# One seven-slot recurrent run per channel group, with its products and the modulation on VectorE, in an eight-core trunk layer

**Trace summary.** How to read it: one execution, slowest core, us unless ns; L and a number is a source line. 1 busy time by engine, 2 the same in 40 slices (tenths; PEclk the granted TensorE clock), 3 DMA queues, 4 the chain that set the end, 5 groups by cost and what they waited for, 6 DMA issues and landing times.

```text
span 996.2 us, 11240 instructions; the slowest of 8 cores (985.1 to 996.2 us)
## 1 busy us (share of the span) xinstructions
PE 878.1 (88%) x4232; PEld 724.3 (73%) x4232; DVE 601.2 (60%) x916; ACT 305.0 (31%) x407; POOL 163.5 (16%) x165
## 2 busy tenths in 40 slices
PE   2996999979989969979999998895785989999993
PEld 1752688768667758858698876793575989999992
DVE  3442899897799898666589697699635330000002
ACT  4432532212323222235355252526274010000001
POOL 0000000000000000013732544633853000000000
PEclk9996999989799979977888898997897999999997
DMA  8458326337246245797245531171222656777763
GB/s 228 160 187 274 107 84 216 105 126 245 79 138 198 89 147 153 224 271 257 64 127 148 190 96 53 54 212 74 80 97 85 200 182 192 228 230 220 229 212 28
DMA packets 53378, 156.63 MB, mean 157 GB/s; under 512 B 5862, under 2 KB 16571, under 8 KB 52428
## 3 DMA queue, kind: packets, MB, share of 16 engines
q1 hardware_dynamic: 41020, 136.11, 45.6%
q0 software_dynamic: 2448, 10.36, 2.8%
q10 hardware_dynamic: 9856, 9.44, 2.8%
HBM read 137.35 MB, written 18.53 MB: 156 GB/s over the span
## 4 chain that ended last, share of the span: by engine, by line
PE 51%; DVE 29%; DMA 5%; ACT 4%; issue 4%; POOL 4%; DVEq 1%; SPq 0%; POOLq 0%; ACTq 0%
PE ps L975 16%; PE ps L1086 5%; PE ps L824 4%; PE ps L825 4%; PE ps L826 4%; PE ps L947 4%; DVE t_b L1591 4%; DVE temps L180 2%; POOL i_b L814 2%; DVE temps L1521 2%; PE ps L883 2%; PE ps L871 2%; PE ps L864 2%; DVE temps L1522 2%; DMA raw<-in_weights 2%
## 5 line engine op out<-in xcount | busy, mean ns | idle before, releaser
L975 PE MATMUL ps<-h,raw 128*128 128x171 f32 x704 | 108.0, 311 | 2.8 <-DVE h L1624 2.8
L824 PE MATMUL ps<-h_hi,w_hi 128*128 128x512 f32 x256 | 105.2, 411 | 2.7 <-DVE w_lo L1461 1.6
L975 PEld LDWEIGHTS ps<-h,raw 128*128 128x128 f32 x704 | 105.1, 192 | 3.5 <-issue 3.0
L825 PE MATMUL ps<-h_lo,w_hi 128*128 128x512 f32 x256 | 103.3, 403 | 0.0
L826 PE MATMUL ps<-h_hi,w_lo 128*128 128x512 f32 x256 | 102.9, 402 | 0.0
L975 PE MATMUL ps<-h_own,raw 128*128 128x171 f32 (+1 forms) x576 | 97.7, 338 | 4.0 <-DMA raw<-in_weights 2.5
L975 PEld LDWEIGHTS ps<-h_own,raw 128*128 128x128 f32 x576 | 96.5, 213 | 6.1 <-issue 3.1
L1639 DVE TENSOR_TENSOR acts<-acts,ps 128x171 f32<-128x171 f32 x22 | 7.3, 333 | 138.9 <-PE ps L975 138.9
L1010 PE MATMUL ps<-ab,fwd 128*128 128x256 f32 x256 | 67.7, 431 | 12.7 <-DVEq L1557 8.5
L1010 PEld LDWEIGHTS ps<-ab,fwd 128*128 128x128 f32 x256 | 55.4, 219 | 24.5 <-DVEq L1557 9.3
L1206 ACT ACTIVATE kst<-ps 128x512 f32<-128x512 f32 (+1 forms) x40 | 22.2, 555 | 156.4 <-PE ps L947 151.1
(11 more groups left out here) (223 smaller groups left out, 1523.9 us busy)
## 6 DMA issues: line engine op xcount, KB each, us to landing
raw<-in_weights SPq DMA_DIRECT2D x194, 512.0 KB, 4.7
k_in<-scratch_k_s SPq DMA_DIRECT2D x36, 256.0 KB, 5.1
scratch_u_s<-u_out POOLq DMA_DIRECT2D x16, 512.0 KB, 3.8
scratch_k_s<-kst ACTq DMA_DIRECT2D x32, 256.0 KB, 3.7
x_tok<-in_x SPq DMA_DIRECT2D x8, 512.0 KB, 14.3
u_in<-scratch_u_s SPq DMA_DIRECT2D x8, 512.0 KB, 5.4
xr<-scratch_u_s SPq DMA_DIRECT2D x8, 512.0 KB, 4.9
decay<-in_decay SPq DMA_DIRECT2D x2, 1024.0 KB, 11.9
```

Of the source, the lines that this page charges most:

```text
L824: mm(out, w_pair[0], x_pair[0], start=first, stop=False)
L825: mm(out, w_pair[0], x_pair[1], start=False, stop=False)
L975: ins = mm(ring.place(u)[:, 0:width], w_at(k), x_at(k), start=k == 0, stop=k == count - 1)
```

**Timings so far.**

| | before |
|---|---|
| time, median of 3 (lowest to highest) | 997.49 us (997.1 to 1006.53) |
| profiled execution: its own time, its span | 998.02 us, 996.2 us (cores 985.1 to 996.2) |
| busy: PE, DVE, ACT, POOL | 878.1, 601.2, 305.0, 163.5 us |
| gate products of the recurrence, L1043 | 60.9 us busy, 128 instructions |
| chain that ended last: PE, DVE, DMA, ACT, POOL | 51%, 29%, 5%, 4%, 4% |
| x_tok loads in the opening, 8 of 512 KB | 14.3 us to landing |
| xr loads, 8 of 512 KB | 4.9 us to landing |
| moved by DMA, mean rate | 156.63 MB, 157 GB/s |

**Task.**

```python
def rglru_scan(x, w_r, b_r, w_i, b_i, lam, h0, reverse, reset):
    r = sigmoid(einsum('blnc,ncd->blnd', xb, w_r) + b_r)      # 8 blocks of 128 channels
    i = sigmoid(einsum('blnc,ncd->blnd', xb, w_i) + b_i)
    a = exp(-RG_C * r * softplus(-lam))
    mult = sqrt(-expm1(2.0 * log_a))                          # 1.0 at the first step if reset
    A, Bc = associative_scan(_lin_combine, (a, mult * (i * x)), axis=1, reverse=reverse)
    h = Bc + A * h0[:, None, :]
    return h, final

def trunk_layer(x, mod, rg_h0, reset, lp):
    sh1, sc1, g1, sh2, sc2, g2 = split(mod, 6)                # mod = silu(c) @ w_ada + b_ada
    h = rmsnorm(x, n1) * (1 + sc1) + sh1
    u_hy, u_fn, u_rx, u_ry, u_g = split(h @ w_in, SPLITS)
    y_a = hyena_branch(u_hy, ...) @ w_a                       # two long convolutions by FFT
    y_b = fnet_branch(u_fn) @ w_b
    xr = depthwise_conv(u_rx, rcw, rcb, 2, 1)
    h_f, s_f = rglru_scan(xr, ..., h0[:, 0], False, reset)
    h_b, s_b = rglru_scan(xr, ..., h0[:, 1], True, reset)
    y_c = ((h_f + h_b) * gelu(u_ry)) @ w_c
    x = x + g1 * ((ga * y_a + gb * y_b + gc * y_c) @ w_o)
    x = x + g2 * (swiglu(rmsnorm(x, n2) * (1 + sc2) + sh2))
```

**Modification.** The two directions of 1024 tokens each become one run of 7 slots of 171 tokens (1197 tokens). A core computes the forward direction up to its own tokens and the backward direction down to them; a slot belongs to one direction, by core, and has its own gate matrices, biases and decay. ScalarE lays the run out in SBUF by a reversed copy and a second copy of 171 tokens (`lay_stream`), from two loads of the same block. The direction's start inside the run is set by a zero in `a` and a term in `i`. All of GpSimd's arithmetic moves to VectorE, in wider pieces for the spectra's products; the evictions of `inv` move from VectorE to ScalarE. The first 16 modulation tiles, which TensorE multiplied, are multiplied on VectorE as the other 32 are. `PH2` keeps its order. Gate matrices, `x_new` and `xr` are loaded from GpSimd's queue, with one buffer each (`xr` had two). The small PSUM ring has four banks instead of three.

```diff
+SLOTS = 7
+RUN = SLOTS * OWN
+PAIRS = -(-SLOTS // 2)
...
-        r_b, i_b, a_b, t_b = ([sb(mixers, f"{x}_b{d}", [P, L]) for d in range(2)] for x in "riat")
-        xr = [sb(mixers, f"xr{s}", [P, L]) for s in range(2)]
-        r_mats = sb(mixers, "r_mats", [P, 4, P])
+        r_b, i_b, a_b, t_b = (sb(mixers, f"{x}_b", [P, RUN]) for x in "riat")
+        xr, x_new = sb(mixers, "xr", [P, 2 * L + 2]), sb(mixers, "x_new", [P, L])
+        r_mats = sb(mixers, "r_mats", [P, 2 * SLOTS, P])
...
-        SMALL = Ring(sem, "small", ps[4:7], small_order)
+        SMALL = Ring(sem, "small", ps[4:8], small_order)
...
+            sp.dma_start(c_row[:], dr["c_row"]).then_inc(c_in, 16)    # now ahead of vec and the tokens
...
 # GpSimd: the spectra's products, i_b*xr, i_b*t_b and the edge columns go; its queue loads
+            for n in range(KD):
+                if n:
+                    pool.wait_ge(stream_made, n)
+                pool.dma_start(x_new[:], dr["u_s"][8 + n]).then_inc(xnew_in, 16)
+                if n:
+                    pool.wait_ge(*A.done_at(("gate", n - 1, 1, PAIRS - 1)))
+                pool.dma_start(r_mats[:], dr["r_mats"][n]).then_inc(mats_in, 16)
+                if n:
+                    pool.wait_ge(xr_used, n)
+                pool.dma_start(xr[:, 0:L], dr["u_s"][8 + n]).then_inc(xr_in, 16)
...
 # TensorE, rgG
-                    for w in GATE_ORDER:
-                        for t in range(2):
+                    pe.wait_ge(stream_made, i + 1)
+                    for w in range(2):
+                        for t in range(PAIRS):
...
+                            for k in range(2 * t, min(2 * t + 2, SLOTS)):
+                                ins = mm(A.place(u)[:, k % 2 * OWN:(k % 2 + 1) * OWN], r_mats[:, 2 * k + w, :],
+                                         xr[:, k * OWN:(k + 1) * OWN], start=True, stop=True)
+                            ins.then_inc(A.done_sem(u), 1)
...
 # ScalarE
+            def lay_stream(n):
+                act.wait_ge(xr_in, 16 * (n + 1))
+                act.wait_ge(xnew_in, 16 * (n + 1))
...
+                own(fn(xr[:, bass.ds(turn, L)], x_new[:, ::-1], ACT.Copy))
+                own(fn(xr[:, bass.ds(head, OWN)], x_new[:, bass.ds(head, OWN)], ACT.Copy))
+                act.sem_inc(stream_made, 1)
...
+                if kind == "rgT" and i + 1 < KD:
+                    lay_stream(i + 1)
...
+                            act.wait_ge(m2_made if w == 0 else rg_done, i)    # rgG, sigmoids by slot
...
                 if kind == "rgE":
+                    for k in range(SLOTS):
+                        own.add(fn(a_b[:, at], r_b[:, at], ACT.Exp, scale=sp_neg[:, col:col + 1]))
+                    for k in range(SLOTS):
+                        own.add(fn(t_b[:, at], r_b[:, at], ACT.Tanh, scale=sp_pos[:, col:col + 1]))
+                    own.settle()
+                    fn(r_b[:], a_b[:], ACT.Square).then_inc(a_made, 1)
...
+                if kind == "inv":                                   # was VectorE's
+                    for f in BIN_ORDER:
+                        B.filled(act, u)
+                        fn(ab[:, row:row + parts, :].rearrange("p a c -> p (a c)"), B.place(u)[:, 0:parts * HC], ACT.Copy).then_inc(B.free_sem(u), 1)
...
 # VectorE
-                if kind == "ada" and i:
+                if kind == "ada":
...
 # multiply(): once per pair of bins
+                    own.loose(tt(spec[:, first:last_row + 1:4, :], temps[:, 0:2 * n:2, :], temps[:, 5:4 + 2 * n:2, :],
+                                 ALU.subtract))
+                    own(tt(spec[:, first + 1:last_row + 2:4, :], temps[:, 1:2 * n:2, :], temps[:, 4:3 + 2 * n:2, :],
+                           ALU.add))
...
                 if kind == "rgM":
-                    for d in range(2):
-                        dve.wait_ge(a_made, 2 * i + d + 1)
-                        stt(t_b[d][:], r_b[d][:], 1.0, t_b[d][:], ALU.add, ALU.mult).then_inc(m2_made, 1)
+                    for t in range(PAIRS):
+                        A.taken(dve, ("gate", i, 1, t))
+                    own(tt(i_b[:], i_b[:], xr[:, 0:RUN], ALU.mult))
+                    dve.sem_inc(xr_used, 1)
+                    dve.wait_ge(a_made, i + 1)
+                    stt(t_b[:], r_b[:], 1.0, t_b[:], ALU.add, ALU.mult).then_inc(m2_made, 1)
+                if kind == "rgT":
+                    dve.wait_ge(mroot_made, i + 1)
...
+                    own(tt(i_b[:], i_b[:], t_b[:], ALU.mult))
...
                 if kind == "rgS":
-                    for d in range(2):
...
+                    own(nc.vector.tensor_tensor_scan(t_b[:], a_b[:], i_b[:], vec[:, col:col + 1], ALU.mult, ALU.add))
```

More of the change, by code:

```diff
@@ L406, in ring_orders @@
 def ring_orders():
-    small, wide, mods, a, b = [("f", 0, 0), ("f", 0, 1)], [], [], [], []
+    small, wide, a, b = [("f", 0, 0), ("f", 0, 1)], [], [], []
     for kind, i, *rest in PH1:
@@ L431, in ring_orders @@
         if kind == "rgG":
-            a += [("gate", i, w, t) for w in GATE_ORDER for t in range(2)]
+            a += [("gate", i, w, t) for w in range(2) for t in range(PAIRS)]
         if kind == "tr":
@@ L444, in ring_orders @@
     a += [x for x in FFN if x[0] != "dn"] + [("n3", 0)]
-    return small, wide, opening, mods, a, b
+    return small, wide, opening, a, b
 def build_program(nc, dr):
@@ L465, in build_program @@
         eps = sb(ctx, "eps", [P, 1])
-        sp_pos = sb(ctx, "sp_pos", [P, 2 * KD])
-        sp_neg = sb(ctx, "sp_neg", [P, 2 * KD])
-        start_at = sb(ctx, "start_at", [P, 3], I32)
+        sp_pos = sb(ctx, "sp_pos", [P, SLOTS * KD])
+        sp_neg = sb(ctx, "sp_neg", [P, SLOTS * KD])
+        start_at = sb(ctx, "start_at", [P, 6], I32)
         fwd = sb(ctx, "fwd", [P, 3 * BINS + len(TURNED), P])
@@ L576, in build_program @@
         u_loaded = [sem(f"u_loaded{s}") for s in range(2)]
-        xr_in, mats_in = [sem(f"xr_in{s}") for s in range(2)], sem("mats_in")
+        xr_in, xnew_in, mats_in, xr_used = sem("xr_in"), sem("xnew_in"), sem("mats_in"), sem("xr_used")
+        stream_made, pad_set = sem("stream_made"), sem("pad_set")
         bias_in = sem("bias_in")
@@ L645, in build_program, with product_parts @@
         WIDE_AT = {u: i for i, u in enumerate(wide_order)}
-        def product_parts(at):
-            n = 4 * (at % 3)
-            return temps[:, n:n + 2, :], temps[:, n + 2:n + 4, :]
+        at_pair = {f: 0 if f in (0, 4, 8, 1, 5) else 1 for f in range(BINS)}
+        def product_parts(f):
+            n = 2 * at_pair[f]
+            return temps[:, n:n + 2, :], temps[:, n + 4:n + 6, :]
         block = ctx.enter_context(nc.Block())
@@ L686, in _ @@
                     stream_to(TILE["fn" if kind == "fp" else kind, i] + 1)
-                if kind == "modc" and i == 0:
-                    sp.dma_start(c_row[:], dr["c_row"]).then_inc(c_in, 16)
+                if kind == "gs":
                     sp.dma_start(fn_ch[:], dr["fn_ch"]).then_inc(fn_in, 16)
@@ L780, in _ @@
             SMALL.all_taken(pool)
-            MOD.all_taken(pool)
             pool.sem_inc(first_over, 1)
[L784 to L796, removed]
-                    for d in range(2):
-                        for t in range(2):
[L799 to L802, removed]
-                    for d in range(2):
[L804 to L814, removed]
+            for n in range(KD):
[8 more added lines that the diff above has]
+                pool.dma_start(xr[:, 0:L], dr["u_s"][8 + n]).then_inc(xr_in, 16)
         @block.tensor
@@ L895, in _ @@
                         ins.then_inc(SMALL.done_sem(u), 1)
[L896 to L920, removed]
                 if kind == "nrm":
@@ L1097, in _ @@
             own = Chain(act, act_step)
+            act.wait_ge(start_in, 16)
+            turn = act.value_load(start_at[0:1, 3:4], min_val=0, max_val=L + 2)
+            head = act.value_load(start_at[0:1, 4:5], min_val=0, max_val=L - OWN)
             def softplus_part(part):
@@ L1156, in _ @@
                     fn(tap_sq[:], taps[:, rest[0], :, :], ACT.Square).then_inc(tapsq_made, 1)
-                if kind == "modc":
-                    u = ("ada", i)
-                    MOD.filled(act, u)
-                    fn(mrow[:], MOD.place(u), ACT.Copy).then_inc(MOD.free_sem(u), 1)
-                if kind == "fy":
-                    act.wait_ge(c_in, 16)
-                    fn(c_row[:], c_row[:], ACT.Silu).then_inc(crow_set, 1)
                 if kind == "gs":
+                    for k in range(CH, KD):
+                        OPEN.taken(act, ("G", k))
                     act.wait_ge(mod_made, 1)
@@ L1236, in _ @@
                     fn(g_o[:, i, :], A.place(item)[:, 0:OWN], ACT.Sigmoid).then_inc(A.free_sem(item), 1)
+                if kind == "rgG" and i == 0:
+                    lay_stream(0)
+                if kind == "rgT" and i + 1 < KD:
+                    lay_stream(i + 1)
                 if kind == "rgG":
-                    for w in GATE_ORDER:
```

(112 more changed lines are left out.)

88 lines of the change are left out of this document (22 added, 66 removed).

**After the run.** Change in run time: +1.9%.

The changed kernel takes 1018.41 us (median of 10, 1012.87 to 1101.15) against 997.51 us before (median of 10). The ratio is 1.0186, with a 95% interval of 1.0150 to 1.0222: about 19 us slower. Disturbed executions, in which one die runs at a lower clock, are left out of all ratios; for the same reason the last experiment's stretches are read on cores 0 to 3 alone.

The account below looks back on a forecast made before the run. Between 411 and 769 us the chain of waits was taken to run mostly over VectorE and what it waits for. Costs of +9, +16, +4, +4 and gains of -5, -6, -8, -8 summed to +6 us: 1003 us, range 980 to 1020.

Parts of the forecast that it names:

- trap: Second list: `inv` stands ahead of `rgE` on ScalarE, so exp, tanh and square wait for the last eviction; +16 us.
- The inverse evictions: Moved to ScalarE: exp, tanh, square delayed, and `rgM`, root, `rgT` ahead of `ibf`; 8 us in each of two places, +16.
- The spectra's products: Second list: GpSimd's products cost VectorE about 25 us, against 15.6 us of waits for GpSimd that go; +9 us.
- set-off: At the spectra's products: 15.6 us of waits for GpSimd that go, counted against about 25 us of added VectorE work.
- a gain elsewhere: Stalls on spectra loads behind the recurrent loads in one queue, with slower scans beside GpSimd, go; -8 us together.
- The loads at the head of the second list: Start of the second list: larger gate matrices and the block's second copy load the DMA engines; +4 us.
- the gate products: TensorE, second list: they shrink from 60.9 to about 34 us, a third of it on the path; -8 us.
- VectorE's waits for GpSimd ahead of the two first scans: Before the first scans: the wait for GpSimd's last product is taken away; -5 us.
- The opening: Start of the kernel: 512 KB more is loaded ahead of the tokens; +4 us.
- What is taken away: Gains: wait before first scans -5, lone group's cycle -6, gate products -8, spectra load stalls and slower scans -8 us.
- the cycle of the group that runs alone: Second list, from sigmoid to sigmoid: 24.1 us becomes about 18; -6 us.
- The strongest rival: GpSimd's 13.2 and 15.6 us waits vanish, TensorE fills inverse delays with projections: 978 us; chance 0.27 of over 1% faster.

Follow-up runs that it names:

- the last experiment: The kernel before the change with only the evictions of inv moved to ScalarE, ahead of rgE in its order: 1017.80 us, ratio 1.0135.

**Why the prediction was right, and which of its terms were too small.**

It said 1003 us, slower with a chance of 0.43, range 980 to 1020; the kernel took 1018.41, ratio 1.0186 (1.0150 to 1.0222). Its direction and its trap hold: moving the inverse evictions to ScalarE puts exp, tanh and square behind them. The sum of +6 us is a third of the measured +19 to +21, and by itself it would have meant a change of under 1%; that the time lies in the range, 1.6 us below its upper end, owes as much to the width of the range as to the sum.

**The cause.** The kernel became slower because two moves, the inverse evictions to ScalarE and the spectra's products to VectorE, each cost about as much as the whole slowdown, while the rest of the change is a gain that pays for only one of them. With the inverse evictions alone back on VectorE the changed kernel took 998.63 us (-20), with the spectra's products alone back on GpSimd 994.14 (-24), with both 976.25: 2.6% faster than before (ratio 0.9736, 0.9618 to 0.9855). So the two moves cost 42 us, and the rest of the change (the shorter recurrent run with its products on VectorE, the modulation, the loads from GpSimd's queue, the fourth PSUM bank) is worth some 21 to 26 us (medians, and ratio); what each of these gives was not tried.

**The inverse evictions: predicted +16 us, measured +18.2.** The prediction said that exp, tanh and square would start only after ScalarE's last eviction, with two of VectorE's steps of the recurrence and the root between them (`rgM`, `rgT`) still ahead of `ibf`, the inverse's last part on VectorE. The trace after shows it line by line (last eviction at 664.33 us, table 1.28, exp 2.41, tanh 2.39, square 1.20, `ibf` at 677.54), the two stretches that hold an `inv` grew by 9.7 and 8.5 us, and the evictions put back took 16.5 us out of them. The same move done alone in the kernel before made it 1.35% slower (0.15% to 2.54%), and these two stretches 8.0 and 9.1 us longer. The Trainium skill, "ScalarE: Activation LUTs", section "What ACT_TABLE_LOAD costs", puts an ACTIVATE at 186 ns plus 0.833 ns per column, and some 93 ns more for a per-partition pointer operand. With the one pointer that exp has here (its scale), an estimate by that page is 422 ns at 171 columns; the trace agrees (exp 425 ns, 56 of them). Seven of them took 2.41 us for 1197 columns, where one of 1024 had taken 1.15.

**The spectra's products: predicted +9 us, measured +13.8 against before, and 24 against having them on GpSimd.** The work was sized right (25.4 us measured, 25 predicted). The step that fell short is the set-off: I counted 15.6 us of vanished waits for GpSimd, but VectorE's idle time at those products fell only from 25.4 to 13.8 us (9.0 ahead of the multiplications of a bin and 4.8 ahead of the subtractions that GpSimd had made), as waits of VectorE for its own last result, 8.3 us, took the place of half of them; and 4.7 us of the fall are waits on the spectra's loads, which the prediction had counted as a gain elsewhere, so without them the move costs 18.5. And the comparison missed that GpSimd, freed of the recurrence, does these products at no more than 0.44 us of wait a bin: 1.72 us a bin against 2.33, 5.5 us for each of the four sets of nine bins; with the products back on GpSimd the stretches that hold one, two and one of these sets fell by 5.6, 9.0 and 4.9 us. The Trainium skill, "GPSIMD Engine Reference", section "Engine selection", says to use VectorE for elementwise products and calls GpSimd about half as fast; the trace agrees on one operation of 256 columns (0.73 us against 0.42), and the run with the products back there shows that it doesn't decide: the slower engine had the time, VectorE had not.

**The loads at the head of the second list: predicted +4 us, measured about +10.** On core 7 the first product of the second list on a loaded block came 13.5 us after the load's issue in place of 7.9, and TensorE's wait for a weight tile behind it grew from 4.7 to 9.0 us: gate matrices of 896 KB in place of 256 KB and a second copy of the block, issued from another queue just ahead of them. Holding those loads back until the blocks had landed gave 3 to 7 us, as the gate products then waited. The stretch up to the end of the first recurrent group holds these 10 us and one of the four sets of products (5.5), and still grew by only 8.4, since VectorE's waits for GpSimd ahead of the two first scans, 8.0 us before on core 7, are gone (predicted: 5).

**The opening: predicted +4 us, measured +3.5.** That it is the 512 KB moved ahead of the tokens was not tried.

**What is taken away: predicted -27 us; about -26 is what the other terms leave** (19.2 us more to the last store's issue, less 3.5, 10, 13.8 and 18.2). It is a remainder and not a measurement, and takes up every error of the other four. Measured of it are the cycle of the group that runs alone, from 24.1 to 18.2 us, the very size predicted, and the gate products, which fell to 40.7 us and not to 34.

So every cost had its sign, and by this account the 13 us that the sum lacked are the set-off of the products (5), the loads (6) and the inverses (2). The strongest rival said that GpSimd's waits vanish whole and that TensorE fills the inverse delays with projections, so that nothing is paid there. Its first half came true, and its second only in the filling: TensorE made 144 and 168 projection products in the two stretches on core 0, but it had made 144 and 170 there before. It was busy for 36.2 us of the second stretch's 43.2, against 34.4 of 34.9, so the longer stretch gave it hardly more to do, and VectorE, idle there for 16.8 us at a stretch, started `ibf` late all the same.

One belief of mine fell in the experiments: reordering the list at the two places (`inv`, `ibf`, then the recurrence) gave only 10 us of the 16 to 20 expected. It took 26 us out of the two stretches and 16 came back behind them, for part of the gap had held VectorE's own work (6.6 us of it at the second place), which moved and didn't vanish.

**What to carry to other kernels.**

Before moving work to an engine that has idle time, look at what stands behind it in that engine's order: here 18 activations, 9.3 us of them, pushed 7.3 us of table load, exp, tanh and square behind the last of them at each of two places, and with those evictions back on it a busier VectorE made the kernel 20 us faster. Moving work off a slow engine pays only if the fast one has the time at that place; set off against it only the waits whose releaser goes, and look for what takes their place. And a gap in the timeline is not all idle: take out of it the work that will have to be done anyway before expecting it back.

**What the runs showed that I had not expected.**

The granted clock is not the same at the same place of the program. Over the second inverse stretch of the changed kernel six cores made a bin's products in 1.73 us and cores 6 and 7 in 2.10. On core 7 the granted clock was 0.52 from 655 to 658 us, so nearly all at the lower level of 1.2 GHz. From 658 to 664 us, where the bins came every 2.10 us, it was 0.81 and so between the two levels, with TensorE busy throughout. At the same products before (634 to 645 us) it was 1.00, the full 2.4 GHz. After:

```profile
655.00:658.00 3.00, 3.00 (x9) 2.37 (x8) 0.00 (x0) 0.02 (x1) 0.34 (x1) 0.52 0.52 173
658.00:664.00 6.00, 6.00 (x24) 5.08 (x24) 0.00 (x0) 1.79 (x3) 0.00 (x0) 0.81 0.00 1
```

The columns are the stretch, busy time (and instructions) of PE, PEld, DVE, ACT and POOL, the granted clock, DMA share and GB/s. The stretch took 44.2 us on those two cores and 43.1 to 43.6 on the others, so medians of all cores, not the slowest one, carry the table above.

A scan on VectorE and a product on GpSimd slow each other down. With the spectra's products back on GpSimd three of the eight scans ran beside one, on core 7 at 574.76 us for instance:

```profile
574.76 3.23 DVE L1558 TENSOR_TENSOR_SCAN t_b<-a_b,vec,i_b 128x1197 f32<-128x1197 f32 x1 [0.33 <-DVE temps L1487]
575.43 3.07 POOL L786 TENSOR_TENSOR spec<-temps 128x256 f32<-128x256 f32 x1
```

Those three took 3.22 to 3.23 us and the other five 2.71 to 2.72, as in the changed kernel, where GpSimd computes nothing. The product beside a scan took 3.07 us; beside VectorE's products of 512 columns, which read PSUM, it took 0.73. That is 1.5 us over eight scans, and was paid back many times.
